# A four-layer hybrid trunk: the convolution mixer by phases, with Toeplitz blocks of 32 tokens

## The edit

In the third mixer, all four tiles of GLU are done first; each result is transposed on VectorE in blocks of 32x32 into `c_yT`, with tokens of a block of 32 on the partitions. The convolution then goes by channel chunks over the whole sequence: for each channel index in a group of 32, one matmul of 128x128 by 64 columns and one by 63 columns (the spill into the next block of 32 tokens), whose weights hold four 32x32 Toeplitz blocks on the diagonal. The host prepares the blocks (`build_toep`, 1 MB for a channel chunk); a DMA brings them into the fifth ring slot, VectorE and GpSimd spread them onto the diagonals of the ring slots in which the GLU weights were, after these are cleared. ScalarE and VectorE evict the results, and VectorE transposes them back into `c_acc`. The layer norm's sums of tiles 0 and 1 are taken along the way, those of 2 and 3 after it; norm, Silu and output projection follow tile by tile. Input and output weights are loaded once. The MLP's input uses `hTp` for its first two tiles, and every following mixer finds its first two tiles normalized in the tail of the MLP ahead of it (before the third mixer it was one). There are five buffers for squares instead of six. Of the functions that are replaced, the diff below shows the new lines alone; the old ones stand above.

```diff
+def build_toep(w_dw):
+    w = np.asarray(w_dw, dtype=np.float32).reshape(CK, 8, 4, 32)
+    out = np.zeros((4, 32, 8, 2, 32, 32), dtype=np.float32)
+    for t in range(32):
+        for to in range(32):
+            k0, k1 = CK - 1 - to + t, t - to - 2
+            if 0 <= k0 < CK:
+                out[:, t, :, 0, :, to] = w[k0].transpose(1, 0, 2)
+            if 0 <= k1 < CK:
+                out[:, t, :, 1, :, to] = w[k1].transpose(1, 0, 2)
+    return np.ascontiguousarray(out.reshape(128, 8, 2 * 32 * 32))
...
-        m_hT = sb("m_hT", (128, KC, S), BF16, ph)
+        h_all = hTp + [sb(f"m_hT{i}", (128, KC, 512), BF16, ph) for i in (2, 3)]
...
+        c_reg = sb("c_reg", (128, 32768), BF16, ph)
+        c_y = sb("c_y", (128, 2, 512), BF16, ph)
         c_sg = [sb(f"c_sg{i}", (128, 512), F32, ph) for i in range(2)]
...
+        c_rs1 = sb("c_rs1", (128, 512), F32, ph)
+    c_yT = [c_reg[:, 16384 + dc * 2048:16384 + (dc + 1) * 2048].rearrange("p (b c) -> p b c", c=32) for dc in range(KC)]
+    c_acc = [c_reg[:, dc * 4096:(dc + 1) * 4096].bitcast(F32) for dc in range(KC)]
+    c_rs = [c_y[:].rearrange("p a b -> p (a b)").bitcast(F32), c_rs1[:]]
+    c_mean = [sdb[0], sdb[1]]
+    c_nr = c_sg
+    c_cT = [h[:].rearrange("p a b -> p (a b)").bitcast(F32) for h in hTp]
...
-        elif tt < ahead(l + 1):
+        elif tt < 2:
             pe_stat(pe, ("n", l + 1, tt))
...
+    LOW, HIGH = (0, 1, 2, 3), (4, 5, 6, 7)
     def pe_mixer_c(pe, l):
...
+        def glu(tt):
             for dc in range(KC):
                 for n in ("ca", "cg"):
                     bk = pe_take(pe, (n, tt, dc))
...
+                    pe.wait_ge(("w", n, dc // 4))
                     pe.wait_ge(("h", l, tt, 7))
...
+                    w = w_slot((n, dc // 4), 8)
                     for kc in range(KC):
...
+                        mm = pe.e.matmul(bk[:], lhsT=w[:, kc, dc % 4 * 128:(dc % 4 + 1) * 128], rhs=hTp[tt % 2][:, kc, :], start=(kc == 0), stop=(kc == 7))
+                    mm.then_inc(*up("banks", (n, tt, dc)))
+        def conv(dc):
+            y = c_yT[dc]
+            pe.wait_ge(("spread", dc, 1))
+            pe.wait_ge(("spread", dc, 3))
+            pe.wait_ge(("yT", 3, dc))
+            for j in range(4):
+                bk = pe_take(pe, ("cv", dc, j), LOW)
+                for c in range(8):
+                    w0, w1 = (w_slot((n, dc % 2), 32)[:, j * 8 + c, :] for n in ("ca", "cg"))
+                    pe.e.matmul(bk[:, c * 64:(c + 1) * 64], lhsT=w0, rhs=y[:, :, j * 8 + c], start=True, stop=False)
+                    mm = pe.e.matmul(bk[:, c * 64 + 1:(c + 1) * 64], lhsT=w1, rhs=y[:, 0:63, j * 8 + c], start=False, stop=True)
+                keys = [("w_used", (n, dc % 2)) for n in ("ca", "cg")] if j == 3 and dc > 5 else []
+                mm.then_inc(*up("banks", ("cv", dc, j), *keys))
...
+        def back0():
+            bks = [pe_take(pe, ("co", 0, dc)) for dc in range(KC)]
+            for kc in range(KC):
+                pe.wait_ge(("z", 0, kc))
+                for dc in range(KC):
+                    pe.wait_ge(("w", "co", dc // 4))
+                    w = w_slot(("co", dc // 4), 8)
+                    mm = pe.e.matmul(bks[dc][:], lhsT=w[:, kc, dc % 4 * 128:(dc % 4 + 1) * 128], rhs=hTp[0][:, kc, :], start=(kc == 0), stop=(kc == 7))
+                    if kc == 7:
+                        mm.then_inc(*up("banks", ("co", 0, dc)))
...
+        glu(0)
+        pe_stat(pe, ("n", l, 2))
+        glu(1)
+        pe_stat(pe, ("n", l, 3))
+        glu(2)
+        glu(3)
+        held = [(pe_take(pe, ("cm", tt), HIGH), pe_take(pe, ("cq", tt), HIGH)) for tt in range(2)]
+        for dc in range(KC + 2):
+            if dc < KC:
+                conv(dc)
+            if dc > 1:
+                for tt in range(2):
+                    stat(*held[tt], tt, dc - 2)
+        back0()
+        for tt in (2, 3):
+            bm, bq = pe_take(pe, ("cm", tt)), pe_take(pe, ("cq", tt))
+            for dc in range(KC):
+                stat(bm, bq, tt, dc)
+            back(tt - 1)
+        back(3)
...
+        def evict(dc):
+            for j in (0, 1):
+                act.wait_ge(("cv", dc, j))
+                act.wait_ge(("acc", dc - 2) if dc > 1 else ("cg", 2 + dc, 7))
+                act.e.activation(out=c_cT[dc % 2].rearrange("p (b c) -> p c b", c=32)[:, j * 8:(j + 1) * 8, :],
+                                 in_=bank(("cv", dc, j))[:].rearrange("p (c b) -> p c b", b=64), func=AF.Copy).then_inc(
+                    *up("conv", ("cT", dc, j), ("drained", ("cv", dc, j))))
+        def stat(tt, dc):
+            for n, func in (("cm", AF.Identity), ("cq", AF.Square)):
+                i, old = sq_ring.take(((n, tt), dc))
+                act.wait_ge(("sq_taken", *old))
+                act.wait_ge(("acc", dc))
+                act.e.activation(out=sqb[i][:], in_=c_acc[dc][:, tt * 512:(tt + 1) * 512], func=func, bias=pv[:, bd + dc:bd + dc + 1], scale=1.0).then_inc(
+                    *up("squares", ("sq", (n, tt), dc)))
...
+        glu(0)
+        act_norm(act, ("n", l, 2), 2, xv(l - 1, 7))
+        glu(1)
+        act_norm(act, ("n", l, 3), 3, xv(l - 1, 7))
+        glu(2)
+        glu(3)
+        for dc in range(KC + 1):
+            if dc < KC:
+                evict(dc)
+            if dc > 0:
+                for tt in range(2):
+                    stat(tt, dc - 1)
+        moments(0)
+        moments(1)
+        for tt in range(NT):
+            ln_root(tt)
+            for dc in range(KC):
+                ln_chunk(tt, dc)
+                if tt in (1, 2):
+                    stat(tt + 1, dc)
+            if tt in (1, 2):
+                moments(tt + 1)
...
-            if tt < ahead(l + 1):
-                dve_norm(dve, ("n", l + 1, tt), l + 1, tt, xv(l, 7), hTp[tt % 2], None)
+            if tt < 2:
+                dve_norm(dve, ("n", l + 1, tt), l + 1, tt, xv(l, 7), hTp[tt], ("w1", l, 28 + tt, 3))
...
+        def glu(tt):
             for dc in range(KC):
                 dve.wait_ge(("ca", tt, dc))
                 dve.wait_ge(("sig", tt, dc))
...
+                dve.wait_ge(("yT", tt, dc - 2) if dc > 1 else ("yT", tt - 1, dc + 6) if tt else None)
+                dve.e.tensor_tensor(out=c_y[:, dc % 2, :], in0=bank(("ca", tt, dc))[:], in1=c_sg[dc % 2][:], op=ALU.mult).then_inc(
                     *up("glu", ("glu", tt, dc), ("drained", ("ca", tt, dc))))
...
+                dve.wait_ge(("glu", tt, dc))
+                dve.e.transpose(out=c_yT[dc][:, tt * 16:(tt + 1) * 16, :].rearrange("p b c -> p (b c)"), in_=c_y[:, dc % 2, :]).then_inc(*up("yT", ("yT", tt, dc)))
+        def clear(i):
+            dve.wait_ge(("cg", 3, 3 + 4 * i))
+            for n in ("ca", "cg"):
+                dve.e.memset(w_slot((n, i), 32).rearrange("p a b -> p (a b)").bitcast(F32), 0.0).then_inc(*up("clear", ("clear", n, i)))
+        def spread(dc, q):
+            lo, hi = 32 * q, 32 * q + 32
+            for part, n in enumerate(("ca", "cg")):
+                dve.wait_ge(("toep", dc))
+                dve.wait_ge(("clear", n, dc % 2))
+                dve.wait_ge(("cv", dc - 2, 3) if dc > 1 else None)
+                src = w_slot(("toep", dc), 4)[lo:hi, 2 * (dc % 2) + part, :].rearrange("p (c t) -> p c t", t=32)
+                keys = [("spread", dc, q)] if part else []
+                dve.e.tensor_copy(out=w_slot((n, dc % 2), 32)[lo:hi, :, lo:hi], in_=src).then_inc(*up("spread", *keys))
+        def evict(dc):
+            for j in (2, 3):
+                dve.wait_ge(("cv", dc, j))
+                dve.e.tensor_copy(out=c_cT[dc % 2].rearrange("p (b c) -> p c b", c=32)[:, j * 8:(j + 1) * 8, :],
+                                  in_=bank(("cv", dc, j))[:].rearrange("p (c b) -> p c b", b=64)).then_inc(
+                    *up("conv2", ("cT", dc, j), ("drained", ("cv", dc, j))))
+            dve.wait_ge(("cT", dc, 1))
+            dve.wait_ge(("cT", dc, 3))
+            dve.e.transpose(out=c_acc[dc], in_=c_cT[dc % 2]).then_inc(*up("acc", ("acc", dc)))
...
+        glu(0)
+        dve_norm(dve, ("n", l, 2), l, 2, v0, hTp[0], ("cg", 0, 7))
+        glu(1)
+        dve_norm(dve, ("n", l, 3), l, 3, v0, hTp[1], ("cg", 1, 7))
+        glu(2)
+        glu(3)
+        for i in range(2):
+            clear(i)
+            spread(i, 2)
+            spread(i, 3)
+        for dc in range(KC):
+            evict(dc)
+            if dc + 2 < KC:
+                spread(dc + 2, 2)
+                spread(dc + 2, 3)
         for tt in range(NT):
...
+            ln_head(tt)
+            if tt:
+                back(tt - 1)
+            for dc in range(KC):
+                ln_chunk(tt, dc)
+        back(3)
...
     def pool_mixer_c(pool, l):
...
+        for h in range(2):
             for n, o in (("ca", 0), ("cg", D)):
...
+                load(pool, (n, h), rows(dram["c_w_in"][0], o + h * 512, o + h * 512 + 512), (8, 512))
+        i, old = w_ring.take(("toep", 0))
+        pool.wait_ge(("w_used", old))
```

(145 more changed lines are left out.)

38 lines of the change are left out of this document (10 added, 28 removed).

## The program it belongs to

```python
def mixer_c(h, w_in, w_dw, b_dw, ln_g, ln_b, w_out):
    a, g = jnp.split(h @ w_in, 2, axis=-1)                 # 1024 -> 2 x 1024
    y = a * jax.nn.sigmoid(g)
    y = lax.conv_general_dilated(y, w_dw[:, None, :], window_strides=(1,),
        padding=[(C_KERNEL - 1, 0)], dimension_numbers=('NWC', 'WIO', 'NWC'),
        feature_group_count=C_WIDTH) + b_dw                # depthwise, causal, 31 taps
    y = jax.nn.silu(layernorm(y, ln_g, ln_b))
    return y @ w_out

def channel_mlp(h, w1, w2):                                # 1024 -> 4096 -> 1024
    return jnp.square(jax.nn.relu(h @ w1)) @ w2

def reference(x, ...):                                     # x: 8 x 2048 x 1024, f32
    for i in range(4):                                     # mixers: a, b, c, a
        x = x + mixer(rmsnorm(x, norm_mix[i]))
        x = x + channel_mlp(rmsnorm(x, norm_mlp[i]), m_w1[i], m_w2[i])
    return rmsnorm(x, norm_final)
```

## Baseline

| | |
|---|---|
| three runs | 3847.32, 3972.82 (median), 4047.82 us |
| profiled execution, its own time | 3858.44 us |
| its span on the slowest core | 3856.6 us |
| spans of the 8 cores | 3835.8 to 3856.6 us |
| granted TensorE clock | 0.962 to 0.967 |
| busy: TensorE / VectorE / ScalarE / GpSimd | 3571.2 / 2143.1 / 1046.5 / 248.5 us |
| share of the chain that ended last: TensorE / VectorE / ScalarE / DMA | 83% / 6% / 3% / 3% |
| of it the convolution, L478 | 4% |
| weights moved by the software DMA queue | 262.17 MB |

### Its profile

How to read it: one execution, slowest core, us unless ns; L and a number is a source line. 1 busy time by engine, 2 the same in 40 slices (tenths; PEclk the granted TensorE clock), 3 DMA queues, 4 the chain that set the end, 5 groups by cost and what they waited for, 6 DMA issues and landing times.

```text
span 3856.6 us, 47266 instructions; the slowest of 8 cores (3835.8 to 3856.6 us)
## 1 busy us (share of the span) xinstructions
PE 3571.2 (93%) x16472; PEld 1593.1 (41%) x16472; DVE 2143.1 (56%) x2906; ACT 1046.5 (27%) x1561; POOL 248.5 (6%) x301
## 2 busy tenths in 40 slices
PE   6899999999977799999998989999799999899996
PEld 2344443444433344443333434444244444344442
DVE  3634544665556665656455566555453543466666
ACT  3434332111122221112223241111253423221112
POOL 1011110000000000000000000000101111000000
PEclk8999999999988899999999999999899999999998
DMA  9899996222247422224222422220599999822202
GB/s 196 118 131 126 150 138 84 44 34 33 44 60 96 63 33 39 39 44 66 44 34 38 62 44 44 33 34 11 74 132 123 126 157 131 111 33 33 44 12 88
DMA packets 306482, 284.31 MB, mean 74 GB/s; under 512 B 4816, under 2 KB 281424, under 8 KB 306256
## 3 DMA queue, kind: packets, MB, share of 16 engines
q0 software_dynamic: 295168, 262.17, 48.6%
q1 hardware_dynamic: 11088, 19.13, 1.6%
HBM read 535.06 MB, written 8.39 MB: 141 GB/s over the span
## 4 chain that ended last, share of the span: by engine, by line
PE 83%; DVE 6%; ACT 3%; DMA 3%; issue 3%; POOL 0%; DVEq 0%; ACTq 0%; POOLq 0%
PE bank L302 24%; PE bank L315 23%; PE bank L374 8%; PE bank L361 8%; PE bank L394 7%; PE bank L478 4%; PE bank L468 3%; DMA ring<-a_w_in 2%; PE bank L447 2%; DMA ring<-a_w_out 1%; PE bank L289 1%; ACT rsq L528 1%; PE bank L497 1%; PE bank L365 1%; DVE m_hT L748 1%
## 5 line engine op out<-in xcount | busy, mean ns | idle before, releaser
L719 DVE TENSOR_TENSOR xT<-bank,xT 128x512 f32<-128x512 f32 x1152 | 787.6, 690 | 451.8 <-PE bank L394 213.1
L302 PE MATMUL bank<-m_hT,ring 128*128 128x512 bf16 x4096 | 931.0, 387 | 39.6 <-DVE m_hT L748 27.4
L315 PE MATMUL bank<-m_aT,ring 128*128 128x512 bf16 x4096 | 912.1, 381 | 7.6 <-DVE xT L719 7.6
L552 ACT ACTIVATE m_aT<-m_rl 128x512 bf16<-128x512 f32 x512 | 322.9, 631 | 1417.4 <-DVE m_rl L756 1417.4
L756 DVE SCALAR_TENSOR_TENSOR m_rl<-bank,m_rstd 128x512 f32<-128x512 f32 x512 | 353.4, 691 | 506.6 <-PE bank L302 497.1
L302 PEld LDWEIGHTS bank<-m_hT,ring 128*128 128x128 bf16 x4096 | 405.9, 99 | 544.0 <-issue 79.7
L315 PEld LDWEIGHTS bank<-m_aT,ring 128*128 128x128 bf16 x4096 | 402.5, 98 | 496.2 <-issue 18.5
L361 PE MATMUL bank<-ring,hTp 128*128 128x512 bf16 x1536 | 367.7, 383 | 36.5 <-DMA ring<-a_w_in 36.5
L374 PE MATMUL bank<-hTp,ring 128*128 128x512 bf16 x1536 | 363.2, 382 | 22.3 <-ACT a_uT L591 22.3
L394 PE MATMUL bank<-a_uT,ring 128*128 128x512 bf16 x1536 | 338.8, 383 | 14.2 <-DVE a_uT L820 9.0
L798 DVE BATCH_NORM_STATS2 a_stats<-a_v 128x6 f32<-128x512 bf16 x192 | 129.3, 690 | 212.5 <-ACT a_v L574 212.4
(11 more groups left out here) (98 smaller groups left out, 1915.0 us busy)
## 6 DMA issues: line engine op xcount, KB each, us to landing
ring<-a_w_in POOLq DMA_DIRECT2D x96, 1024.0 KB, 18.8
ring<-m_w POOLq DMA_DIRECT2D x64, 1024.0 KB, 9.0
ring<-a_w_out POOLq DMA_DIRECT2D x64, 768.0 KB, 9.6
ring<-c_w_in POOLq DMA_DIRECT2D x16, 1024.0 KB, 10.8
xT<-x SPq DMA_DIRECT2D x8, 1024.0 KB, 13.8
ring<-b_w_in POOLq DMA_DIRECT2D x8, 1024.0 KB, 9.4
ring<-b_w_out POOLq DMA_DIRECT2D x8, 1024.0 KB, 10.0
ring<-c_w_out POOLq DMA_DIRECT2D x8, 1024.0 KB, 10.5
```

Source lines behind the costliest of these rows:

```text
L302: mm = pe.e.matmul(bk[:], lhsT=w[:, kc, fc * 128:(fc + 1) * 128], rhs=m_hT[:, kc, tt * 512:(tt + 1) * 512], start=(kc == 0), stop=(kc == 7))
L315: mm = pe.e.matmul(bk[:], lhsT=w[:, fc, dc * 128:(dc + 1) * 128], rhs=m_aT[i % 2][:, fc, :], start=(fc == 0), stop=(fc == 3))
L552: act.e.activation(out=m_aT[i % 2][:, fc, :], in_=m_rl[fc % 2][:], func=AF.Square).then_inc(*up("hidden", ("aT", l, i, fc)))
L719: dve.e.tensor_tensor(out=xs(dc, tt), in0=bank(use)[:], in1=xs(dc, tt), op=ALU.add).then_inc(*up("x_sum", ("x", dc, tt, v), ("drained", use)))
```

## Measured

Change in run time: -3.2%.

The changed kernel is faster: its time is 0.9683 of that before (95% interval 0.966 to 0.9706). Against 3847.32 and 3850.39 us before, that is 122 us; when the experiments ran, the kernel before took 3853.56 to 3857.69 us, by which it would be 127 to 131 us. The profiled execution has a span of 3725.8 us instead of 3856.6 us.

A forecast was written before the change was run, and what follows sets the result against it. TensorE was taken to bound the third mixer, mostly by its convolution. Terms 121 + 8 + 70 + 120 = 319 us instead of 479, about 5 returned, took 3858 to about 3705 us; forecast 3715 us, leaning upward, range 3630 to 3850 us.

The forecast's parts named there:

- The sum: Third mixer: 121 + 8 + 70 + 120 = 319 us instead of 479 us, 160 us less, about 5 us returned.
- Four terms: Third mixer: GLU 121 us, before the first convolution matmul 8 us, convolution 70 us, norm and output 120 us.
- 5 us given back in the MLP ahead of it: A second tile normalized in the tail of the MLP before the third mixer costs about 5 us of the gain.
- GLU: First phase of the third mixer: GLU with two statistics waits takes about 121 us.
- Wait before the convolution: Third mixer, between GLU and convolution: 8 us before the convolution's first matmul.
- Convolution: Third mixer: VectorE's evictions, transpose and small copies take 7 to 9 us for each of eight chunks, about 70 us.
- Norm and output: Last phase of the third mixer, no longer hidden under the next tile's convolution: about 120 us in all.
- I estimate 25 to 30 us a tile: Norm and output, per token tile: VectorE's reciprocal, eight pairs and eight additions, ScalarE's Silu and squares; 25 to 30 us.
- The 50 us for TensorE's narrow matmuls: Convolution: 512 matmuls of 64 columns, each with its own weight load, need about 512 x 0.098 = 50 us.
- the 98 ns of a weight load: Convolution: time a load of this size took before the change, used as TensorE's time for each narrow matmul.
- The strongest way to no gain: Convolution: VectorE and GpSimd copies and transposes take 28 us a chunk, not 8; time near 3850 us; within 2%: 0.10.

## Review

### Why the prediction was right in its direction and its cause, and 24 to 33 us too high in the gain

**The main cause was named and is shown.** The prediction said that TensorE's convolution of 226.4 us sets the mixer's time and that narrow Toeplitz matmuls shorten it. With the order by phases, the single load of the weights and the tiles normalized ahead kept, and the old 512-column tap matmuls put back in place of the blocks and the copies and transposes that serve them, the kernel took 3875 to 3880 us, 0.6% more than the kernel before took at the same time (ratio 1.0056); with the narrow ones it takes 3727 us. The convolution stretch is 221.0 us in the one and 66.2 us in the other. So the blocks bring all of the gain, and the new order alone brings none: with the old matmuls in it the kernel took about 22 us more than before the change. It lays bare a phase of 137 us of norm and output, in which TensorE is busy for 85 us; before the change that work stood beside the next tile's convolution.

**The size.** The sum took 155 us off the profiled run (3858 to about 3705 us); the profiled spans differ by 131 us, the times by 122 us. For the spread of the repeated times 10 us were put on top, which makes the 3715 us that were forecast. That the 3727 us measured lie only 12 us above it is in part luck: those 10 us have nothing to do with the phase that was mis-sized.

Four terms were added up to 319 us for the mixer, 160 us less than 479 us, with 5 us given back in the MLP ahead of it. The profile has 341 us and 9 us. GLU: 121 us forecast, 123.7 measured. Wait before the convolution: 8 forecast, 11.1 measured (the last GLU result is done on VectorE at 1917.8 us; two memsets of 1.76 us and four copies follow until 1926.0 us). Convolution: 70 forecast, 66.2 measured. Norm and output: 120 forecast, 140.1 measured. (The last two meet at the last convolution matmul; the statistics after it fall to the fourth.) The 479 us were misread too: the last output matmul before the change ends at about 2256.8 us, not 2261 us, so the mixer was 474.6 us long and got 133.5 us shorter. With 9 us lost ahead of it and 6.5 us gained behind it, that makes the 131 us.

**The step that failed** is "I estimate 25 to 30 us a tile" for norm and output. It counted each engine's work and took it as overlapped. But VectorE's program holds all eight additions of a tile ahead of the norm of the next one, and the additions wait for the output matmuls, so that these matmuls (16.5 us) and the norm with its squares (17 us) followed each other: the norms of tiles 2 and 3 begin 36.3 and 35.2 us after the one before. With the additions put between the norm chunks, and no other edit, they begin 27.0 us after the one before, within the 25 to 30 us; the phase took 121.8 us and the kernel 3706.5 to 3714.1 us. That is close to the forecast's 120 us, so this one order accounts for nearly all of the term's error.

**Right in size for a wrong reason.** That the convolution came out near the forecast is luck. Its 70 us were worked out from VectorE's work, 7 to 9 us a channel chunk. With six chunks' copies and loads left out (VectorE 38.9 us instead of 51.1 us busy) the stretch stayed at 66.2 us. TensorE sets it: 64 matmuls at 0.110 us and four statistics matmuls at half clock (0.43 us each) make 8.7 us a chunk, the pace in the trace. VectorE's own work, 51.1 us, is less than the stretch. The 50 us for TensorE's narrow matmuls were also reached by a poor road, though 512 x 0.110 = 56 us is not far from it: the 98 ns of a weight load are its length and no rate. In the first mixer, before the change, four 128-column matmuls with a load each start 0.056 us apart (256.03 to 256.20 us), while each of their loads lasts 98 ns. The rate that counted here was 110 ns, which no row before the change showed.

**The strongest way to no gain did not come.** It asked for 28 us of copies and transposes on each chunk. A copy onto the diagonal took 0.67 us on VectorE and 1.06 us on GpSimd, a transpose of 128x2048 2.31 us; all of VectorE's work for a chunk is about 7 us (four copies, two evictions of 1.03 us, one transpose), beside four copies of 1.06 us on GpSimd.

### What to carry to other kernels

Where full-width matmuls multiply by diagonal matrices, blocks that put a small dimension of the data into the contraction shorten the stretch as long as the matmul count times the measured start-to-start time comes out below it: here 512 x 0.110 us against 226 us. What the new order lays bare is to be taken off (here the order alone made the kernel about 22 us slower). When a pipeline by tiles is turned into phases, price the last phase by the order of instructions on each engine: an addition that waits for TensorE, put ahead of work that is ready, makes two overlappable pieces follow each other (18 us here). A lower granted clock cost time here only where the matmuls' own start-to-start time changed with it: the 512-column ones went from 0.22 to 0.43 us, the narrow ones stayed at 0.11 us.

### What the runs showed of the hardware that was not expected

TensorE's clock fell in the stream of narrow matmuls. In the changed kernel the granted clock is 0.50, the lower of its two levels, in the whole convolution, with TensorE busy 63.8 of 66.2 us. In a run in which the first chunk's blocks were spread during the last GLU tile and twelve unused 512-column matmuls were put ahead of the convolution, TensorE came into it at a granted clock of 1.00 and without a pause; it showed 0.83 from 1920 to 1924 us and 0.50 from there on, with narrow matmuls since 1918.2 us. The Trainium skill, page TensorE: Matmul & The Clock Gate, Part 1, has the clock at half when the engine is idle and at full when it is busy; the two levels agree with the trace, but here the clock fell while the engine was occupied.

The narrow matmuls cost the same at both levels: 0.11 us from start to start at 1.00 and at 0.50. A short burst in the first mixer before the change is faster, at a granted clock of 1.00: four 128-column matmuls with a fresh load each, between full-width ones, take 0.22 us until the next one starts, 0.056 us each.

```profile
256.03 0.39 PE L383 MATMUL bank<-a_wmb,a_v 128*128 128x128 bf16 x4
256.25 1.89 PE L374 MATMUL bank<-hTp,ring 128*128 128x512 bf16 x8
```

The same page, Back-to-back issue gap, gives about 81 ns for a lasting stream of loads and 128-column matmuls; here half as many columns took 110 ns, and the measurement decides. It also names about 62 ns of sequencer time for a matmul when hardware decoding is off; whether that sets the 110 ns for a load and a matmul was not tried.

What sets the 110 ns stays open, and a rival is left that no run touches: the narrow matmuls read their moving operand from `c_yT` with a step of 32 elements, those of the burst read adjacent ones. On each of the eight cores of the changed kernel the next start comes 111 ns after a 64-column matmul and 109 ns after a 63-column one (medians), with a load of the same size for each, which speaks for the columns having a part in it. If the step is the cause, another layout would make the convolution shorter still; that is not shown.

The half clock is paid by the wide matmuls in and right behind the convolution: the statistics matmuls there start 0.43 us apart, where full-width ones at full clock start 0.22 us apart.
